# The weight stream read as two column halves per chunk: rows of 4 KB in place of 8 KB

### What does this kernel compute?

```python
D_MODEL, SEQ, DEPTH, CHUNK = 1024, 512, 2, 64
D_FF = 2816
for l in range(DEPTH):
    h = rmsnorm(x, norm_mix[l])
    proj = h @ w_in[l]                      # u, q, k, v
    a = multiscale_pool(u, pool_w[l], pool_scale[l]) @ w_branch_pool[l]
    b = swa_sink_attention(rope(q), rope(k), v, sinks[l]) @ w_branch_attn[l]
    gates = sigmoid(h @ w_gate[l] + b_gate[l])
    x = x + (g_a * a + g_b * b) @ w_out[l]
    h2 = rmsnorm(x, norm_ffn[l])
    x = x + (silu(h2 @ w_ffn_gate[l]) * (h2 @ w_ffn_up[l])) @ w_ffn_down[l]
return rmsnorm(x, norm_final)
```

### Which lines change?

Each chunk is stored as two column halves one behind the other: first the left half of all 128 partitions, then the right half. The load reads, for each partition, one row from each half, and puts both side by side in the same place of the ring. The bytes, the order of the chunks, the waits and all arithmetic are as before. A chunk of 2048 columns is read in 256 rows of 4 KB, 512 KB apart for one partition, in place of 128 rows of 8 KB.

```diff
@@ in the SyncE program, for every chunk n of width w @@
-                sp.dma_start(ring[:, n % SLOTS, 0:w], stream[OFFSETS[n]:OFFSETS[n + 1]].rearrange(
-                    "(p w) -> p w", w=w)).then_inc(landed[n % SLOTS], 16)
+
+                sp.dma_start(ring[:, n % SLOTS, 0:w].rearrange("p (h w) -> p h w", h=2),
+                             stream[OFFSETS[n]:OFFSETS[n + 1]].rearrange("(h p w) -> p h w", h=2, p=P)
+                             ).then_inc(landed[n % SLOTS], 16)
@@ in kernel(), on the host @@
         chunk = np.concatenate([a[n][l, k * P:(k + 1) * P, c:c + w] for n, k, c, w in tiles], axis=1)
-        parts.append(chunk.reshape(-1))
+        parts.append(chunk.reshape(P, 2, -1).transpose(1, 0, 2).reshape(-1))
     stream = np.concatenate(parts)
```

### What does the profiler show before the change?

How to read it: one execution, slowest core, us unless ns; L and a number is a source line. 1 busy time by engine, 2 the same in 40 slices (tenths; PEclk the granted TensorE clock), 3 DMA queues, 4 the chain that set the end, 5 groups by cost and what they waited for, 6 DMA issues and landing times.

```text
span 354.1 us, 3647 instructions; the slowest of 8 cores (349.9 to 354.1 us)
## 1 busy us (share of the span) xinstructions
PE 310.3 (88%) x1437; PEld 182.2 (51%) x1437; DVE 160.7 (45%) x165; ACT 141.5 (40%) x144; POOL 33.8 (10%) x41
## 2 busy tenths in 40 slices
PE   8599999979897999999999999998996766757775
PEld 3263487757574888888888763532331211211112
DVE  1324557958979588988998520312200000000003
ACT  2405485646672877777777231310120010102001
POOL 3423910250000000000000003000000000000000
PEclk9999999999999999999999999999999999999999
DMA  7999999999999999999999999999999999999992
GB/s 213 314 343 342 343 338 343 331 340 335 329 354 341 339 337 321 342 327 338 341 324 348 328 340 342 324 349 332 329 348 326 343 332 340 329 335 345 335 338 84
DMA packets 17226, 115.81 MB, mean 327 GB/s; under 512 B 2021, under 2 KB 2405, under 8 KB 4410
## 3 DMA queue, kind: packets, MB, share of 16 engines
q1 hardware_dynamic: 16418, 113.91, 95.4%
q10 hardware_dynamic: 664, 1.64, 1.6%
q0 software_dynamic: 128, 0.03, 0.1%
HBM read 115.32 MB, written 0.26 MB: 326 GB/s over the span
## 4 chain that ended last, share of the span: by engine, by line
PE 56%; DMA 35%; DVE 4%; issue 2%; ACT 2%; SPq 0%; ACTq 0%
DMA ring<-stream 35%; PE psum L607 12%; PE psum L609 11%; PE psum L608 11%; PE psum L641 7%; PE psum L630 3%; PE psum L598 3%; DVE ring_lo L1130 3%; PE psum L588 2%; PE psum L700 1%; PE psum L703 1%; ACT w_hi L353 1%; PE psum L777 1%; PE psum L747 1%; PE psum L760 1%
## 5 line engine op out<-in xcount | busy, mean ns | idle before, releaser
L1130 DVE TENSOR_TENSOR ring_lo<-ring,w_hi 128x2048 fp32r<-128x2048 f32 x47 | 108.4, 2317 | 30.9 <-ACT w_hi L353 30.6
L353 ACT ACTIVATE w_hi<-ring 128x2048 fp32r<-128x2048 f32 x47 | 89.6, 1916 | 39.3 <-PE psum L609 31.6
L641 PE MATMUL psum<-ring,nT 128*64 128x512 f32 (+2 forms) x288 | 61.5, 553 | 17.5 <-DMA ring<-stream 17.3
L607 PE MATMUL psum<-w_hi,n_lo 128*128 128x512 f32 (+1 forms) x120 | 46.7, 389 | 1.9 <-DVE n_lo L1138 1.9
L641 PEld LDWEIGHTS psum<-ring,nT 128*64 128x64 f32 x288 | 19.7, 136 | 52.7 <-issue 49.3
L609 PE MATMUL psum<-w_hi,n_hi 128*128 128x512 f32 (+1 forms) x120 | 45.6, 380 | 0.0
L608 PE MATMUL psum<-ring_lo,n_hi 128*128 128x512 f32 (+1 forms) x120 | 45.5, 379 | 0.0
L1315 DVE SCALAR_TENSOR_TENSOR gate<-psum,rstd,gate 128x512 f32<-128x512 f32 (+2 forms) x9 | 6.3, 703 | 57.7 <-PE psum L641 57.0
L641 PE MATMUL psum<-ring,hT 128*64 128x512 f32 (+1 forms) x100 | 21.3, 552 | 9.5 <-DMA ring<-stream 9.5
L630 PE MATMUL psum<-ring,nT 128*128 128x512 f32 (+1 forms) x64 | 25.1, 543 | 4.2 <-DMA ring<-stream 4.2
L607 PEld LDWEIGHTS psum<-w_hi,n_lo 128*128 128x128 f32 x120 | 22.6, 188 | 8.3 <-DVE n_lo L1138 2.7
(11 more groups left out here) (198 smaller groups left out, 320.5 us busy)
## 6 DMA issues: line engine op xcount, KB each, us to landing
ring<-stream SPq DMA_DIRECT2D x100, 1024.0 KB, 9.3
ring<-stream SPq DMA_DIRECT2D x9, 768.0 KB, 9.6
ring<-stream SPq DMA_DIRECT2D x2, 512.0 KB, 9.9
con<-consts ACTq DMA_DIRECT2D x1, 608.0 KB, 14.2
x<-x_main SPq DMA_DIRECT2D x1, 512.0 KB, 4.2
poolw<-pool_w ACTq DMA_DIRECT2D x1, 512.0 KB, 19.4
xe<-x_extra ACTq DMA_DIRECT2D x1, 256.0 KB, 10.0
ring<-stream SPq DMA_DIRECT2D x1, 256.0 KB, 8.4
```

Of the source, the lines that this page charges most:

```text
L353: return nc.scalar.activation(dst, src, ACT.Copy, scale=scale)
L607: nc.tensor.matmul(out, lhs_lo[:, k, :], hi, start=start, stop=False)
L641: mm = nc.tensor.matmul(psum[h * HALF:(h + 1) * HALF, bank, 0:width], lhs(k), w[:, 2 * i + h, :], start=k == k_first, stop=k == k_last)
L1130: nc.vector.tensor_tensor(ring_lo[n % SLOTS][:, 0:WIDTHS[n]], ring[:, n % SLOTS, 0:WIDTHS[n]], w_hi[:, j % HI_SLOTS, 0:WIDTHS[n]].bitcast( ...
```

### How fast was the old version?

| what | before |
|---|---|
| time, median of 3 | 358.19 us (358.11 to 359.34) |
| the profiled execution | 356.53 us, span 354.1 us on the slowest core |
| PE busy | 310.3 us (88%) |
| DVE busy, ACT busy | 160.7 us, 141.5 us |
| stream queue (q1) | 16418 packets, 113.91 MB |
| one 1 MB load, issue to landing (median) | 9.3 us, 100 loads |
| mean granted TensorE clock of the cores | 0.979 to 1.000 |

### What did the forecast say?

The prediction took the weight stream to bound the kernel, with the same bytes in twice as many packets: 358.2 us plus 4 us (1.2% of 344 us) gave 362 us, with a range of 352 to 371 us.

### What happened to the run time?

Slower: a run takes 1.7% more time than it did.

| | before | after |
|---|---|---|
| time, median of 6 runs each, same chips | 359.60 us | 365.39 us |
| ratio of the times | | 1.017 (95%: 1.0132 to 1.0209) |
| the profiled execution | 356.53 us, span 354.1 us | 366.50 us, span 364.1 us |
| DMA packets, bytes | 17226, 115.81 MB | 31562, 115.81 MB |
| mean rate over the span | 327 GB/s | 318 GB/s |

What follows compares the result with a forecast made beforehand.

Steps and rivals of the forecast that it cites:

- the stream sets the end: Weight stream, 2.1 to about 346 us: time moves one for one with its rate; 8 us follow the last transfer.
- The price of a packet: Weight stream: twice as many packets lengthen its 344 us by 1.2%, 4 us, or by 2.4%, 8 us; lower figure taken.
- The forecast's other working: Line through 8 KB rows at 339 GB/s and 6 KB at 329: 35 ns per packet, whole stream 9% longer.
- a shared limit hides most of a packet's price: DMA engines: a limit they share hides most of each packet's price, so 4 us was taken, not 8 us.
- two places could be faster: Chunk loads: two places spread 16 engines' requests better, 349 GB/s for 337, 12 us less, 346 us; faster by over 0.5%: 0.22.

### Why the time rose, and why the prediction was right in its direction and short in its size

**The main cause.** Each 1 MB load of the weight stream became 256 packets (contiguous rows) in place of 128, and a packet has a price of its own on a path that bounds the whole kernel. With 4 KB rows cut from the old layout, read from one place and kept apart by 256 unread bytes, the kernel took 366.06 us against 356.52 us (ratio 1.0251, 1.0213 to 1.0289). With 8 KB rows read from two places 512 KB apart it took 356.99 us (ratio 0.9999). With 2 KB rows, kept apart in the same way, it took 379.04 us. So the loss comes with the number of packets, and not with the distance.

TensorE's clock does not explain it. A mean granted clock of 0.87 to 0.91 on two or more cores came with every eight-core run of the kernels with 4 KB or 2 KB rows, but cores that kept 0.95 or more lost as well: their mean span was 352.5 us before and 361.6 us with the change, 359.9 us with 4 KB rows from one place, 375.1 us with 2 KB rows.

The table has 8 cores first, mean rate from 20 to 240 us; then the same program on one core alone, from 12 to 40 us. The time of 8 KB on one of the 16 DMA engines is 8192 bytes times 16 over the rate.

| rows | 8 cores: GB/s | 8 KB on an engine | per extra packet | one core: GB/s | 8 KB on an engine | per extra packet |
|---|---|---|---|---|---|---|
| 8 KB (before) | 339.6 | 386.0 ns | | 428 | 306.2 ns | |
| 4 KB, two places (the change) | 330.0 | 397.2 ns | 11.2 ns | 420 | 312.1 ns | 5.9 ns |
| 4 KB, one place | 331.4 | 395.5 ns | 9.5 ns | | | |
| 2 KB, one place | 318.0 | 412.2 ns | 8.7 ns | 408 | 321.3 ns | 5.0 ns |

In a second stretch of the core alone, from 240 to 280 us, the rates are 425, 416 and 406 GB/s: 6.7 ns per extra packet with 4 KB rows and 4.8 ns with 2 KB rows.

**That the stream sets the end: right.** The last load ended 10 us later in the chain (356.1 in place of 346.2 us), what follows it stayed at 8 us, and the span grew by 10.0 us, from 354.1 to 364.1 us. Told per packet it is the same loss: 14,336 extra packets over 16 engines are 896 on each, times 11.2 ns is 10.0 us. The medians moved by 5.8 us, from 359.60 to 365.39 us. The rate of 321 to 354 GB/s that the forecast gave for every slice does not hold for the first two and the last, which show 213, 314 and 84.

**The price of a packet: the term that was mis-sized.** The forecast took 1.2% of a 344 us stream, 4 us on top of 358.2 us, and so 362 us. The stream lost 2.9% of its rate, and the time came to 365.39 us; 1.4 us of the miss is the start, since the median before came to 359.60 us.

The 1.2% was a misread row. It came from 6 us near the end of the stream on core 2 of the kernel before, at 331 GB/s against 335, taken for a stretch whose rows have 4 KB on average. (Against 339 GB/s the same row gave 8 us.) The packets of that window, 338 to 344 us:

```profile
DMA packets 366, 1.99 MB, mean 331 GB/s; under 512 B 34, under 2 KB 34, under 8 KB 261
```

Without the 34 of under 512 B these are 332 rows of 5.9 KB on average, and 105 of them are still of 8 KB. From 340 to 346 us the rows of core 2 are narrower, 4.5 KB on average, and yet it reads 355 GB/s: its DMA share is 0.99, that of the other seven cores only 0.40 to 0.82, as their loads end between 341.9 and 345.2 us. So the end of the stream could not show the price of 4 KB rows with all cores reading. That 4 us came out as near as it did to 5.8 us was luck.

The forecast's other working, a straight line through the rates of 6 KB and 8 KB rows on core 2, would have given 35 ns a packet, three times too high. Its windows were too short for the question: on core 5 of the kernel before, the stretch with 6 KB rows (first line) shows no loss against the 8 KB rows behind it.

```profile
294.00:312.00 18.00, 12.75 (x70) 4.96 (x68) 0.75 (x1) 1.07 (x2) 0.00 (x0) 1.00 1.00 345
312.00:338.00 26.00, 17.69 (x77) 4.41 (x72) 0.62 (x1) 1.98 (x3) 0.00 (x0) 1.00 1.00 340
```

On core 2, the one that was read, the same two stretches show 329 and 339 GB/s; the means of all eight cores are 340.1 and 341.0. A difference of 1% to 3% can't be read from 6 to 18 us of one core.

**That a shared limit hides most of a packet's price: wrong.** For this reason the forecast took the lower of its figures. The limit is there: alone, one core reads 428 GB/s, and 340 with all eight. But these runs show it hiding nothing. A packet costs 4.8 to 6.7 ns more where the engines run at 425 to 428 GB/s, and 8.7 to 11.2 ns where the shared limit holds them at 340.

The Trainium skill, "HBM Reference", section "Specifications (TRN2)", says that the two cores of a pair share their memory's bandwidth, about 358 GB/s each, and that one alone reads about 425. By that, the trace agrees for the core alone (428); with eight cores streaming it shows less, 340.

The Trainium skill, "DMA: Bandwidth & Descriptors", section "Why small descriptors are slow (HBM only)", gives about 3 cycles per packet beside one for every 32 bytes. An estimate from that page is 262 cycles for two rows of 4 KB in place of 259 for one of 8 KB, 1.2% more. The core alone showed 1.9% to 2.1%, and eight cores 2.9%: the direction agrees, and the measured size is larger.

**That two places could be faster: did not come.** The forecast's strongest way to a faster time was that reading at two places spreads the requests better. With the packets of before and two places, the rate was 339.4 GB/s against 339.6. The Trainium skill ("DMA: Bandwidth & Descriptors", "Latency and other measured facts") has 207 GB/s per direction for partitions 512 KiB apart, against 214 at full rate, and half of that only from 4 MiB. These runs show no loss at 512 KB; their loads read from only two places, and the rows of each place are neighbours.

**What stays open.** Why a packet's price is 1.7 to 1.9 times as high with eight cores, by these rates, was not tried further. Nor was why the kernels with more packets ran with a lower clock on some cores, or why the change lost 9.1 us on cores at 0.95 or more where as many packets from one place lost 7.4 us. Two of the kernels with narrower rows had unread bytes between the rows, and 8 KB rows with such gaps were not run. No run here tells a fixed time per packet from fewer bytes on their way per packet.

### What carries over to other kernels?

Where a stream of loads bounds the kernel and the engines are busy all the time, count its packets: the price of one, times the extra packets on each engine, is the loss, here 8.7 to 11.2 ns times 896. Of the rows tried here, 8, 4 and 2 KB, the longest were the best, and placing them at two places 512 KB apart cost nothing. Before a price is read from a short stretch, count the packets in that very window, and see whether the other cores are still reading. Where compute holds the stream back the price nearly vanishes, as with one core, where doubling the packets moved single runs from 322.10 to 323.51 us.

### What did the runs show of the hardware that was not expected?

- The price of a packet is not hidden behind the shared limit: 5.9 to 6.7 ns for one core, which reads 425 to 428 GB/s with 8 KB rows, and 11.2 ns with eight cores, which read 340 (the same 4 KB rows).
- The time to issue a load depends on its shape: a median of 328 ns before, 368 ns with the change, 540 ns with padded rows, whether two or four per partition, and 535 ns with 8 KB rows from two places. It cost nothing: the last of these took 0.9999 of the time before.
- A lower granted clock of TensorE did not slow the stream with the change. In the profile after, cores 4 and 5 had a mean clock of 0.895 and 0.889 and spans of 361.5 and 361.1 us; cores 0 to 3 had 0.972 to 0.984 and 361.8 to 364.1 us; cores 4 and 5 read 330 and 331 GB/s from 20 to 240 us, and core 0, the slowest, 327. With 4 KB rows from one place it did set the end: in all four runs a core with a clock of about 0.9 ended last, and such cores took 2.5 us longer on average than the others.
- A lower clock on some cores was more frequent with more packets. Two or more cores had a mean clock of 0.87 to 0.91 in all 14 runs with 4 KB or 2 KB rows on eight cores, and in 6 of the 25 runs with 8 KB rows whose clocks are on record (3 of 15 of the kernel before, 3 of 10 with two places). Why is open.
